# Moving the add of the imaginary products from the vector engine to POOL in a long convolution

**Profiler page.** How to read it: one execution, slowest core, us unless ns; L and a number is a source line. 1 busy time by engine, 2 the same in 40 slices (tenths; PEclk the granted TensorE clock), 3 DMA queues, 4 the chain that set the end, 5 groups by cost and what they waited for, 6 DMA issues and landing times. The chain is left out here.

```text
span 2913.7 us, 33539 instructions
## 1 busy us (share of the span) xinstructions
PE 2718.2 (93%) x13372; PEld 1560.0 (54%) x13372; DVE 1449.7 (50%) x2017; ACT 812.0 (28%) x1672; POOL 424.2 (15%) x501
## 2 busy tenths in 40 slices
PE   5999999999999999969889888699889999999997
PEld 3444444667676676835555554355444444444487
DVE  6454431333332322359999999598662122222343
ACT  5232321343444343512222221122431112000132
POOL 0000000000000000024444444334000000000000
PEclk8999999999999999979999998899999999999999
DMA  5521221001011010031111111213531030010122
GB/s 201 209 97 73 98 83 62 23 27 52 27 52 50 27 52 14 24 118 33 33 62 62 46 36 45 85 38 117 185 96 44 22 130 29 25 33 29 32 78 87
DMA packets 103762, 192.03 MB, mean 66 GB/s; under 512 B 4927, under 2 KB 78887, under 8 KB 103224
## 3 DMA queue, kind: packets, MB, share of 16 engines
q1 hardware_dynamic: 88280, 115.05, 12.5%
q0 software_dynamic: 15184, 68.56, 6.3%
q10 hardware_dynamic: 144, 6.29, 0.7%
HBM read 141.55 MB, written 54.62 MB: 67 GB/s over the span
## 5 line engine op out<-in xcount | busy, mean ns | idle before, releaser
L1040 PE MATMUL ps<-mem 128*128 128x512 f16 (+1 forms) x8448 | 1540.6, 342 | 15.8 <-DVE mem L2114 8.0
L1040 PEld LDWEIGHTS ps<-mem 128*128 128x128 f16 x8448 | 843.2, 102 | 675.6 <-issue 32.1
L1207 PE MATMUL ps<-mem 128*128 128x512 f32 (+1 forms) x1104 | 453.8, 565 | 43.4 <-DVE mem L1843 18.4
L1207 PEld LDWEIGHTS ps<-mem 128*128 128x128 f32 x1104 | 214.3, 199 | 276.6 <-issue 255.2
L1741 DVE TENSOR_TENSOR mem<-ps,mem 128x512 f32<-128x512 f32 (+2 forms) x144 | 79.8, 554 | 438.5 <-PE ps L1141 409.5
L1309 PE MATMUL ps<-mem 128*128 128x512 f32 x576 | 252.2, 597 | 0.9 <-DVE mem L2013 0.9
L1471 ACT ACTIVATE mem<-ps 128x512 f32<-128x512 f32 (+1 forms) x144 | 72.5, 504 | 412.4 <-PE ps L1154 412.4
L1309 PEld LDWEIGHTS ps<-mem 128*128 128x128 f32 x576 | 110.3, 192 | 134.9 <-issue 131.5
L696 ACT ACTIVATE mem<-mem 128x2048 f16<-128x2048 f32 x48 | 96.0, 2000 | 269.7 <-DVE mem L715 248.4
L1263 PE MATMUL ps<-mem 128*128 128x256 f32 x768 | 169.1, 379 | 0.0
L722 DVE SCALAR_TENSOR_TENSOR mem<-mem 128x2048 f16<-128x2048 f32 x48 | 112.7, 2349 | 111.9 <-ACT mem L696 111.9
(11 more groups left out here) (170 smaller groups left out, 2430.0 us busy)
## 6 DMA issues: line engine op xcount, KB each, us to landing
mem<-in_w_in SPq DMA_DIRECT2D x44, 1024.0 KB, 5.2
s_uc<-mem POOLq DMA_DIRECT2D x24, 768.5 KB, 3.9
mem<-s_uc SPq DMA_DIRECT2D x18, 1024.0 KB, 6.4
s_og<-mem POOLq DMA_DIRECT2D x72, 132.0 KB, 2.0
mem<-s_og POOLq DMA_DIRECT2D x12, 792.0 KB, 5.1
mem<-c_dec SPq DMA_DIRECT2D x8, 896.0 KB
s_hn<-mem POOLq DMA_DIRECT2D x1, 6912.0 KB, 19.6
mem<-s_hn SPq DMA_DIRECT2D x3, 2304.0 KB, 20.8
```

Of the source, the lines that this page charges most:

```text
L1040: mm = pe.matmul(out, lhs(a, k), rhs(b, k), start=(k == 0 and x == 0), stop=(k == KD - 1 and x == 2))
L1207: mm = pe.matmul(out, ftab[:, P * tab:P * tab + P], a[:, comp, :], start=(x == 0), stop=(x == len(terms) - 1))
```

**Starting point.**

| | us |
|---|---|
| median of 3 runs (2914.77 to 2917.61) | 2915.36 |
| the profiled execution: time | 2915.53 |
| the profiled execution: span | 2913.7 |
| PE busy in the span | 2718.2 (93%) |
| DVE busy | 1449.7 (50%) |
| ACT busy | 812.0 (28%) |
| POOL busy | 424.2 (15%) |

**Computes.**

```python
def _long_conv(z, h_fwd, h_bwd, skip):
    length = z.shape[1]
    kcirc = jnp.concatenate([h_fwd, jnp.zeros((1, c), jnp.float32), h_bwd[:0:-1]], axis=0)
    spec = jnp.fft.rfft(zf, n=2 * length, axis=1) * jnp.fft.rfft(kcirc, axis=0)[None]
    y = jnp.fft.irfft(spec, n=2 * length, axis=1)[:, :length]
    return y + zf * skip.astype(jnp.float32)
```

**Change tried.** The add of the two halves of the imaginary products is taken out of DVE's `product_long`, with the wait ahead of it, and put into POOL's `combine_long`, between the add of the real products and the two operations that use both.

```diff
@@ combine_long (POOL)
                 nc.gpsimd.tensor_tensor(yf[:, 2 * p:2 * p + 2, :].rearrange("p b c -> p (b c)"), pr[:, 0:4 * FQ], pr[:, 4 * FQ:8 * FQ],
                                         ALU.add).then_inc(S["f_r"], 1)
                 pool.wait_ge(S["f_r"], g + 1)
+                wait_free(pool, uz[i][2 * p + 1])
+                nc.gpsimd.tensor_tensor(pi[:, 0:4 * FQ], pi[:, 0:4 * FQ], pi[:, 4 * FQ:8 * FQ], ALU.add).then_inc(S["f_im"], 1)
                 pool.wait_ge(S["f_im"], g + 1)
                 nc.gpsimd.tensor_tensor(y[:, :, 0, :], y[:, :, 0, :], part_[:, :, 1, :], ALU.subtract)
                 nc.gpsimd.tensor_tensor(y[:, :, 1, :], y[:, :, 1, :], part_[:, :, 0, :], ALU.add).then_inc(S["f_y"], 1)
@@ product_long (DVE)
                             chain(op)
                         else:
                             op.then_inc(bank_free[fbank(u)], 1)
-                settle()
-                wait_free(dve, um)
-                pi = pq[2 + p % 2]
-                dve.tensor_tensor(pi[:, 0:4 * FQ], pi[:, 0:4 * FQ], pi[:, 4 * FQ:8 * FQ], ALU.add).then_inc(S["f_im"], 1)
```

**After the run.** Slower: a run takes 0.85% more time than it did.

| | before | after |
|---|---|---|
| median, us (lowest to highest) | 2915.45 (2914.77 to 2917.61) | 2940.18 (2937.56 to 2943.24) |
| span of the profiled execution, us | 2913.7 | 2938.5 |
| DVE busy | 1449.7 | 1447.1 |
| POOL busy | 424.2 | 517.4 |

The ratio is 1.0085, with a 95% interval of 1.0069 to 1.0101: the kernel is slower by 24.7 us. DVE gave 32 adds away, and its busy time fell by only 2.6 us.

The account below looks back on a forecast made before the run. The prediction took the vector engine (DVE) as the bound: each long item gains 10.7 us against 6.8 us taken away, 3.9 us more, 31 us for eight, giving 2946 us. It predicted 2944 us, between 2912 and 2960 us.

Parts of the forecast that it names:

- That DVE sets the pace, so that its time passes into the end: Where the change acts, DVE is busy 73.54 of 75 us, so its time changes pass nearly one to one into the end.
- That POOL would be behind when the even butterfly comes: Before round 3, backlogged POOL puts six operations instead of two among DVE's six SBUF operations: about 7 us more per item.
- The odd butterfly: In DVE's butterfly after round 3, POOL's new add falls in too: 2.4 us more for each item.
- DVE's wait for TensorE: DVE, ahead in rounds 1 and 2 of a long item, waits some 1.3 us for TensorE's spectra.
- The last long item: Counted as one of eight long items, each forecast to take 3.9 us more.
- The way to the other side: POOL's backlog gone before the even butterfly, or turns passing several DVE operations: 2875 us; chance of over 0.2% faster 0.17.

**Why the prediction was right in its direction and size, and where its terms were off.**

The change was forecast to make the kernel slower, 2944 us with a range of 2912 to 2960 us; it took 2940.18 us, against 2915.45 us before. The terms of the forecast add up to 2946 us, and no reason is given for the 2 us between that and 2944. That the total came so near is partly luck: one term was too large and another too small by nearly as much.

**The main cause.** POOL and the vector engine (DVE) exclude each other, instruction by instruction, where DVE reads two operands from SBUF. The 32 adds moved to POOL stretch DVE's butterflies, which work from SBUF to SBUF: those of rounds 2 and 3 lie on them, and those of rounds 0 and 1 delay POOL, so that its instructions come to lie there. A butterfly add that takes 1.23 us undisturbed took 3.4 us. With the POOL add cut from 1024 to 16 columns, and all instructions and semaphores left in place, the kernel took 2888.85 us, 24.9 us less than the kernel before in place of 24.7 us more: the width of these adds is worth some 50 us. With the add left on DVE and one more of the same shape put on POOL, the kernel took 2972.6 us against 2913.73: the disturbance alone, with nothing taken from DVE, costs 58.9 us. The Trainium skill, page "SBUF — State Buffer", section "Who interferes with whom", states that a DVE instruction with two SBUF inputs contends with a GpSimd instruction that reads SBUF; it calls the shared port pair an exclusive lock, where the order of issue decides who blocks. The trace agrees: DVE's add, begun 0.1 us after POOL's of 2.35 us, took 3.33 us, while the products with one operand in PSUM kept 1.21 us.

**That DVE sets the pace, so that its time passes into the end.** This held. It was busy 98% of the stretch before, and its own account of one item nearly gives the item's growth. Read from the two timelines, after against before: even butterfly +4.3 us, odd butterfly +2.2, waits for TensorE +3.4, products +0.1, and 7.0 taken away (four adds of 1.3 us with their gap, and 1.7 us for which one of them had stood behind a POOL add). That is 3.0 us more; this item grew by 3.2 us, and the mean of six by 3.15.

**That POOL would be behind when the even butterfly comes.** This held too, but the term was mis-sized: forecast were six POOL operations among the butterfly's six and 7 us, and the trace has four (2.35, 2.35 and twice 1.27 us undisturbed) and 4.3 us more than before. DVE reached the butterfly later than forecast, since it had waited for TensorE, and POOL had by then finished the round before.

**The odd butterfly.** Forecast were 2.4 us more, measured 2.2 us.

**DVE's wait for TensorE.** Forecast 1.3 us for each item, measured 3.45 us in this item and 3.1 in the mean of six: this is the second mis-sized term, and it nearly makes up for the first (10.7 us of additions forecast, 10.0 measured in this item). TensorE's granted clock was 0.75 over the first 13.6 us of the item, where the same item of the kernel before had 1.00. In other items the kernel before had 0.75 too, without a wait of DVE: the long wait stands only where the lower clock and DVE's relief come together. With the add on POOL in rounds 0 and 1 alone the clock stayed at 1.00 there, the wait at the filter tiles of round 2 was 0.84 us instead of 2.13, and the kernel took 2924.49 us against the 2913.73 of before.

**The last long item.** It was counted like the others and lost 4.4 us instead of 3.15. The next item is a wide one, POOL makes its filter sums in all four rounds, and DVE waited 6.95 us for the last of them.

**The way to the other side**, that most of 54 us might be saved, needed POOL's backlog to be gone before the butterfly. It wasn't. The price named for it, 40 us, does not follow from TensorE's 65.33 busy us of 75 either: those leave 8.7 us idle in an item of 67.6, more than the 6.8 taken from DVE. Even with nearly all of POOL's add gone only 25 us were to be had, because DVE then waits for TensorE at single points (34 us in all), however much TensorE is idle elsewhere.

**TensorE waiting for POOL's last round** was not among the forecast's terms. It appears in the changed kernel, 18.9 us in seven items, before the last inverse transform. With POOL's add in rounds 2 and 3 alone that wait is 11.7 us and the kernel takes 2929.26 us; with it in rounds 0 and 1 alone there is no such wait, and the kernel is still slower than before. After this wait TensorE waits once more for DVE's odd butterfly, 7.7 us in seven items and 0.88 us in the one accounted for above. So in that item DVE and not POOL set the time at which TensorE went on. That it costs nothing at all was not shown by a run of its own.

**What to carry to other kernels.**

That POOL is idle for most of the span does not make work moved to it from VectorE (DVE) free: look at what VectorE does at the moment when POOL gets to it. In this kernel it cost next to nothing beside products with a PSUM operand (1214 ns against 1208). Beside operations that read two SBUF operands it cost VectorE nearly the whole duration of the POOL instruction, 2.35 us, almost twice that of the add that it gave away. And look at who sets the pace next: in the item accounted for above, VectorE lost 3.4 of the 4.4 us that it had gained in rounds 0 and 1 by waiting for TensorE.

**What was not expected of the hardware.**

- With work queued on both sides, POOL and DVE alternated, one instruction each, in the stretches looked at, and a short DVE instruction waited like a long one: an operation of 0.68 us took 1.75 us, and up to 2.7 us. That suggests that many small SBUF operations suffer more than a few large ones; no run compared the two.
- POOL's add of 1024 columns took 2.35 us undisturbed, the one of 16 columns 0.22 us (median).
- The granted clock over the first 13.6 us of an item was 0.75 to 0.87 in all six items of the changed kernel looked at, where TensorE had stood idle for 2.1 to 2.2 us at the start, and 1.00 in all six with POOL's add in rounds 0 and 1 alone, with 0 to 0.8 us of idle time there. In the kernel before it was 1.00 in three of the six and 0.75 to 0.87 in the other three. But that kernel kept 1.00 in one item after 2.05 us of standing, and the one with the add in rounds 2 and 3 alone after 2.17 us, so this pause by itself does not decide it. What does was not settled.
